# Dense units of the output projection shifted to the later turns of a GLA loop

## The chip, the cores and the metric

The kernel runs on one core of a Trainium2 chip. The metric is the device time of one execution in microseconds. A core has a matrix engine (TensorE, PE in the profile), a vector engine (VectorE, DVE), a scalar engine (ScalarE, ACT), GpSimd (POOL) and SyncE (SP), which issues most of the transfers. They run their own instruction streams and meet through semaphores.

## The reference

One inference step of a small hybrid decoder, for 1024 prompt tokens and 32 sample tokens (8 sequences of 4), model width 1024. Layer 0 is the one that matters here:

```python
p = rmsnorm(x, g_norm) @ w_in              # q, k, v, g, a_lr, u
o, s_gla_new = gla_chunked(q, k, v, log_a, s_gla)      # 4 heads, dk 64, dv 128
o = rmsnorm(o, g_head) * silu(g)
y5, ... = s5_scan(u, ...)
z = gelu(y5); z = z * sigmoid(z @ w_glu + b_glu)
mix = concatenate([o, z]) @ w_out          # rows of o, rows of z
x = x + mix
```

`gla_chunked` is a gated linear attention: inside a chunk a masked score matrix with decays, times the values; between chunks a state per head that decays and takes up keys times values. Then come an MLP, a second layer with a gated recurrence, another MLP and a final norm. Everything is float32.

## The kernel before

All activations lie with channels on the 128 partitions and the T = 1056 tokens in the free dimension. A float32 product is made from three passes over high and low parts (`PASSES`: high x high, low activation x high weight, high activation x low weight), each a 128x128 weight load and a product of 352 columns. Weights are streamed: a raw tile comes by DMA into `WR` (2 buffers), ACT writes the high part to `WH` (`hi`, line 1033), DVE the low part to `WL` (`lo_w`, line 1526), 4 slots each.

The output projection of layer 0 is split into the half fed by z (weights `ez0` to `ez3`), which is ready when the GLA loop starts, and the half fed by o (`eo0` to `eo3`), which needs the result of the loop. The half of z is cut into 24 **units**: unit u is row block u // 3 of the output and token third u % 3, twelve products of 352 columns (`z_unit`, line 795). DVE adds each one to the residual (`z_add`, line 1898), whose part SP loads from `in_x_t` into one of three places of `LA` and stores to `xz_scratch` after the addition (`load_xs`, line 463, and the loop at line 473). Two PSUM banks take the units in turn, so unit u waits until unit u - 2 has been read (`ez_read`), and every sixth waits for a new weight.

The GLA loop runs over 16 **turns**: two pairs of heads (p = 0, 1), eight chunks of 128 tokens each. On PE a turn `it` has these parts:

- **front** of turn it + 1 (`gla_front`, line 757): the transpose of a key block (line 762) and eight score products of 32 columns (line 768), which need the key blocks `KX` from DVE and the key transpose before it copied by ACT (`KTR`).
- one dense unit, `z_unit(it)`.
- **back** of turn it (`gla_back`, line 772): the product with the carried state (line 779, left out for the first chunk of a pair), the scores with the values (line 783), and keys with values for the new state (line 791). It needs the masked scores `SC` of DVE.

A matrix product in plain float32 shows as two instructions in the trace.

On DVE a turn is: `SC`, the key blocks of turn it + 2 (`key_blocks`, `KX`), the addition of a unit, the update of the state `S` after the back, and in turns 0 and 2 to 5 a step that prepares the second pair (`pair_blocks`, `pair_queries`, `pair_keys`, `pair_carried`, `pair_key_ends`, lines 1929 to 1939). On ACT a turn copies `KTR` and the outputs of the back; after turns 1 and 3 it computes the exponentials of the second pair. In turns 7 and 12 ACT and DVE convert the weights `eo0` and `eo1` once units 0 to 5 and 6 to 11 are done.

After turn 15 the sample tokens follow, with very small products (lines 829, 836, 847) between units 16, 17 and 18, then the head norms and units 19 to 23. The order of every engine's stream is written out by hand; nothing is scheduled at run time.

Of the kernel before, what the change touches and what calls it, by code (L numbers as in the profile page):

```python
# [81 lines left out]
def index(names):  # L82
    return {name: n for n, name in enumerate(names)}
# [6 lines left out]
for _n in range(1, KT):  # L90
    ODD_W += [f"gate{_n - 1}"] + ([f"xb{_n + 2}"] if _n + 2 < KT else [])
ODD_W.append(f"gate{KT - 1}")
STREAM = index(["u0", "u1", "u2", "u3", "q0", "g0", "q1", "k0", "g1", "k1", "g2", "g3", "alr",
                "v0", "v1", "v2", "v3", "glu0", "glu1"] + [f"ez{j}" for j in range(KT // 2)]
               + [f"eo{j}" for j in range(KT // 2)]
               + [f"mlp0_{n}" for n in range(MLP_TILES)]
               + ODD_W
               + [f"outo{m}" for m in range(KT)] + [f"mlp1_{n}" for n in range(MLP_TILES)])
# [2 lines left out]
POOL_LOADS = 27  # L101
ORDER = (6, 7, 4, 5, 2, 3, 0, 1)
UNITS = KT * 3


_odd = ["xb0", "xb1"]
# [39 lines left out]
def trunk_kernel(nc, x_t, w_stream, par_d, par5_d, cst_d, w_a2, w_ri, st_gla, odd_lru, odd_conv,  # L146
# [8 lines left out]
    with ExitStack() as ctx:  # L155
        def sem(name):
            return ctx.enter_context(nc.semaphore(name))
# [94 lines left out]
        def z_bank(u):  # L252
            b = ms[:, 1, :] if u % 2 else glb[:, 4, :] if u < 20 else ms[:, 0, :]
            return b[:, 0:CH]
# [60 lines left out]
        ez_done, ez_read = sem("ez_done"), sem("ez_read")  # L315
# [25 lines left out]
        def cols_of(c):  # L341
            return slice(c * CH, (c + 1) * CH)
# [15 lines left out]
        def split_wait(eng, n, per=0):  # L358
            eng.wait_ge(w_ready, per + (n + 1))
# [23 lines left out]
        def _(sp):  # L383
# [79 lines left out]
            def load_xs(u):  # L463

                if u >= 3:
                    sp.wait_ge(xz_out[(u - 3) % 2], 16 * ((u - 3) // 2 + 1))
                sp.dma_start(XS[:, cols_of(u % 3)], x_t[ORDER[u // 3]][:, cols_of(u % 3)]).then_inc(xs_in[u % 3], 16)
# [4 lines left out]
            load_xs(1)  # L472
            for u in range(UNITS):
                if u == 12:
# [6 lines left out]
                sp.dma_start(xz_scr[ORDER[u // 3]][:, cols_of(u % 3)], XS[:, cols_of(u % 3)]).then_inc(xz_out[u % 2], 16)  # L481
                if u + 2 < UNITS:
                    load_xs(u + 2)
# [8 lines left out]
            for e in range(2):  # L492
                sp.wait_ge(xz_out[e], 16 * UNITS // 2)

# [49 lines left out]
        def _(pe):  # L544
            def mm(out, lhs, rhs, start, stop):
                return pe.matmul(out, lhs, rhs, start=start, stop=stop)  # L546
# [210 lines left out]
            def gla_front(it):  # L757
                p, c, b = it // NGC, it % NGC, it % 2
                pe.wait_ge(pair_ready, p + 1)
                if it >= 1:  # L760
                    pe.wait_ge(kt_ready, it)
                pe.transpose(ms[:, 0, 0:P], EE[p][:, c * GC:(c + 1) * GC], ident).then_inc(kt_done, 1)
                pe.wait_ge(kx_ready, it + 1)
                if it >= 2:
                    pe.wait_ge(sc_ready, it - 1)
                for i in range(NBL):
                    at = (c * NBL + i) * 2 * BL
                    last = pe.matmul(glb[:, b, i * 2 * BL:(i + 1) * 2 * BL], KX[:, b, i * GC:(i + 1) * GC],  # L768
                                     QM[p][:, at:at + 2 * BL], start=True, stop=True)
                last.then_inc(sc_done, 1)  # L770
# [24 lines left out]
            def z_unit(u):  # L795

                j, c = u // 3, u % 3
                n, col = STREAM["ez0"] + j // 2, j % 2 * 512
                if u == 0:
                    pe.wait_ge(xl_done, SPLIT["o"])  # L800
                if u % 6 == 0:
                    split_wait(pe, n)
                if u >= 2:
                    pe.wait_ge(ez_read, u - 1)
                for k in range(4):
                    for i, (w, x) in enumerate(PASSES):
                        last = mm(z_bank(u), w[:, n % SLOTS, col + k * P:col + (k + 1) * P], XOPS[x](4 + k)[:, cols_of(c)],
                                  k == 0 and i == 0, k == 3 and i == 2)
                last.then_inc(ez_done, 1)
# [44 lines left out]
            for it in range(2 * NGC):  # L854
                if it + 1 < 2 * NGC:
                    gla_front(it + 1)
                z_unit(it)
                gla_back(it)
            sample_scores()
            z_unit(16)  # L860
# [146 lines left out]
        def _(act):  # L1007
# [23 lines left out]
            def hi(n, loads=0):  # L1031

                if n < POOL_LOADS:
                    act.wait_ge(w_first[n % RAW], 16 * (n // RAW + 1))
                else:
                    act.wait_ge(w_in[n % RAW], loads + 16 * ((n - POOL_LOADS) // RAW + 1))
                act.activation(WH[:, n % SLOTS, :], WR[:, n % RAW, :], ACT.Copy).then_inc(w_hi, 1)  # L1037
# [248 lines left out]
            def pair_rest(p):  # L1286

                act.wait_ge(pair_sums, 2 * p + 2)
                act.activation(EX[p], EX[p], ACT.Exp).then_inc(pair_exps, 1)
# [28 lines left out]
            def read_kt(it):  # L1318
                act.wait_ge(kt_done, it + 1)
                if it >= 2:  # L1320
                    act.wait_ge(kv_done, it - 1)
                act.activation(KTR[:, it % 2, :], ms[:, 0, 0:P], ACT.Copy).then_inc(kt_ready, 1)

            read_kt(0)
            for it in range(2 * NGC):
                p, c, b = it // NGC, it % NGC, it % 2
                if it + 1 < 2 * NGC:
                    read_kt(it + 1)
                act.wait_ge(o_done, it + 1)

                act.activation(Q[:, p, c * GC:(c + 1) * GC], glb[:, 2 + b, 0:GC], ACT.Copy)
                act.activation(K[:, p, c * GC:(c + 1) * GC], glb[:, 2 + b, GC:2 * GC], ACT.Copy).then_inc(o_read, 1)

                if it == 1:
                    pair_decays(1)
                if it == 3:
                    pair_rest(1)
                if it in (7, 12):
                    act.wait_ge(ez_done, 6 if it == 7 else 12)
                    hi(STREAM["eo0"] + (it == 12))  # L1340
            act.wait_ge(so_done, 1)
            four = glb[:, 2, 0:128].rearrange("p (a e n) -> p a e n", a=2, e=2)
            act.activation(Q[:, :, SEQ:T], four[:, :, 0, :], ACT.Copy)
# [11 lines left out]
            for first in (0, 2):  # L1355
# [8 lines left out]
                if first == 0:  # L1364
                    for h in (2, 3):
                        head_square(h)
                        head_hi(h - 2)
                    act.wait_ge(ez_done, UNITS)
                    hi(STREAM["eo3"])
# [106 lines left out]
        def _(dve):  # L1476
# [3 lines left out]
            def tt(out, a, b, op):  # L1480
                return dve.tensor_tensor(out, a, b, op)  # L1481
# [44 lines left out]
            def lo_w(n, per=0):  # L1526

                dve.wait_ge(w_hi, per + (n + 1))
                tt(WL[:, n % SLOTS, :], WR[:, n % RAW, :], WH[:, n % SLOTS, :].bitcast(F32), ALU.subtract)\
                    .then_inc(w_ready, 1)  # L1530
# [367 lines left out]
            def z_add(u):  # L1898

                bank = z_bank(u)  # L1900
                row = XS[:, cols_of(u % 3)]
                dve.wait_ge(xs_in[u % 3], 16 * (u // 3 + 1))
                dve.wait_ge(ez_done, u + 1)
                tt(row, row, bank, ALU.add).then_inc(ez_read, 1)
# [5 lines left out]
            for it in range(2 * NGC):  # L1910
                p, c, b = it // NGC, it % NGC, it % 2
                dve.wait_ge(sc_done, it + 1)
                if it >= 2:
                    dve.wait_ge(o_done, it - 1)
                tt(SC[:, b, :].rearrange("p (e i n) -> p i e n", e=2, n=BL),
                   glb[:, b, 0:2 * GC].rearrange("p (i e n) -> p i e n", e=2, n=BL),
                   over(tri.unsqueeze(2), [P, NBL, 2, BL]), ALU.mult).then_inc(sc_ready, 1)
                if it + 2 < 2 * NGC:
                    key_blocks(it + 2)
                z_add(it)  # L1920
                dve.wait_ge(kv_done, it + 1)
                if c == 0:
                    dve.tensor_copy(S[:, p, :], glb[:, 5, 0:P]).then_inc(s_ready, 1)
                else:
                    dve.wait_ge(s_ready, it)
                    stt(S[:, p, :], S[:, p, :], gs[p][:, 4, c:c + 1], glb[:, 5, 0:P], ALU.mult, ALU.add)\
                        .then_inc(s_ready, 1)

                if it == 0:
                    pair_blocks(1)  # L1930
                if it == 2:
                    dve.wait_ge(qm_zero, 1)
                    pair_queries(1)
                if it == 3:
                    pair_keys(1)
                if it == 4:
                    pair_carried(1)
                if it == 5:
                    pair_key_ends(1)
                if it in (7, 12):  # L1940
                    lo_w(STREAM["eo0"] + (it == 12))
            dve.wait_ge(sm_done, 1)
            dve.wait_ge(o_done, 2 * NGC)
            tt(SC[0:32, 0, 0:128].rearrange("p (e n) -> p e n", e=4), glb[0:32, 0, 0:128].rearrange("p (e n) -> p e n", e=4),
# [392 lines left out]
```

## Time and profile before

| | us |
|---|---|
| median of 3 runs | 2349.11 |
| lowest and highest run | 2340.26, 2349.56 |
| the profiled execution's own time | 2353.24 |
| its span in the trace | 2351.4 |
| GLA loop, first product to last back | about 330 to 421 |

The profile is that of one execution. Its times are microseconds from the start of the span. The loop is under 4% of the span, so the page's totals say little of it; the views used below are cut to the loop. PEclk is the granted clock of PE as a share of full speed; it has the two levels 0.50 (1.2 GHz) and 1.00 (2.4 GHz), and a stretch in between holds both.

### The profile page before, as it was taken

To read this page: it belongs to the slowest core of one execution; us is meant where nothing else is said; L and a number is where in the kernel's file an instruction comes from. 1 tells how busy PE (TensorE), PEld (TensorE's weight loads), DVE (VectorE), ACT (ScalarE), POOL (GpSimd) and SP (SyncE) were. 2 spreads that over 40 slices of the span, in tenths; PEclk is the share of its full clock that TensorE was granted. 3 is DMA by queue.
4 is the path that set the end of the run, shared out by engine and by line. 5 is a ranking of instruction groups with operands and counts; after the bars stand their busy time and mean duration, and the time that the engine had idled before them with its cause. 6 is when DMAs were issued, how large, how long until landed. Compare 5 with 4: busy or idle time off the path is not lost.

```text
span 2351.4 us, 32438 instructions
## 1 busy us (share of the span) xinstructions
PE 2281.7 (97%) x13986; PEld 2212.8 (94%) x13986; DVE 1197.8 (51%) x1331; ACT 647.3 (28%) x700; POOL 23.1 (1%) x39
## 2 busy tenths in 40 slices
PE   7999989999999999999999998999999999999997
PEld 7988679899999999999999887999999999999996
DVE  8776557464334434443448766544443443444344
ACT  5223532342111111111115545333112111111113
POOL 0000000000000000000000000000000000000001
PEclk9999979799999999999999999999999999999999
DMA  4334213331111111111111111111111111111102
GB/s 167 108 103 122 94 62 106 119 116 44 54 45 45 36 54 45 45 53 45 37 44 48 41 41 47 42 45 45 37 54 45 45 45 44 45 45 54 45 27 74
DMA packets 59257, 141.69 MB, mean 60 GB/s; under 512 B 6368, under 2 KB 30512, under 8 KB 59184
## 3 DMA queue, kind: packets, MB, share of 16 engines
q1 hardware_dynamic: 52848, 122.84, 15.5%
q0 software_dynamic: 3888, 14.16, 1.8%
q10 hardware_dynamic: 2448, 3.64, 0.4%
q8 instruction: 56, 0.92, 0.2%
q14 instruction: 17, 0.14, 0.0%
HBM read 121.08 MB, written 19.53 MB: 60 GB/s over the span
## 4 chain that ended last, share of the span: by engine, by line
PE 89%; DVE 6%; ACT 3%; issue 1%; DMA 1%; SPq 0%; ACTq 0%; DVEq 0%; POOLq 0%
PE acc L546 83%; PE ms L546 2%; DVE TT L1481 1%; PE acc L768 1%; ACT TT L1146 0%; DVE XP L1481 0%; DVE XL L1484 0%; ACT L1146 0%; DVE WL L1481 0%; PE acc L847 0%; DMA y_scratch<-G 0%; PE acc L783 0%; DMA WR<-in_w_stream 0%; DMA VH<-y_scratch 0%; PE ms L599 0%
## 5 line engine op out<-in xcount | busy, mean ns | idle before, releaser
L546 PE MATMUL acc<-XH,WH 128*128 128x352 f32 x2608 | 857.3, 329 | 37.7 <-ACT TT L1146 14.1
L546 PE MATMUL acc<-XH,WL 128*128 128x352 f32 x2608 | 844.7, 324 | 0.0
L546 PE MATMUL acc<-XL,WH 128*128 128x352 f32 x2608 | 842.5, 323 | 0.0
L546 PEld LDWEIGHTS acc<-XH,WH 128*128 128x128 f32 x2608 | 493.9, 189 | 50.2 <-issue 32.6
L1481 DVE TENSOR_TENSOR X<-X,acc 128x1056 f32<-128x1056 f32 (+1 forms) x288 | 343.2, 1193 | 386.2 <-PE acc L546 386.2
L546 PE MATMUL acc<-HH,WH 128*128 128x352 f32 x1536 | 496.6, 323 | 1.4 <-DVE X L1481 1.4
L546 PEld LDWEIGHTS acc<-XL,WH 128*128 128x128 f32 x2608 | 497.0, 191 | 0.0
L546 PE MATMUL acc<-HH,WL 128*128 128x352 f32 x1536 | 495.9, 323 | 0.0
L546 PE MATMUL acc<-HL,WH 128*128 128x352 f32 x1536 | 495.3, 322 | 0.0
L546 PEld LDWEIGHTS acc<-XH,WL 128*128 128x128 f32 x2608 | 493.7, 189 | 0.0
L1037 ACT ACTIVATE WH<-WR 128x1024 fp32r<-128x1024 f32 x179 | 184.9, 1049 | 619.7 <-PE acc L546 554.1
L1484 DVE SCALAR_TENSOR_TENSOR TT<-acc,RS 128x1056 f32<-128x1056 f32 x64 | 80.5, 1258 | 419.1 <-PE acc L546 410.3
L546 PEld LDWEIGHTS acc<-HH,WH 128*128 128x128 f32 x1536 | 288.4, 188 | 3.1 <-issue 1.7
L546 PEld LDWEIGHTS acc<-HL,WH 128*128 128x128 f32 x1536 | 288.4, 188 | 1.3
L546 PEld LDWEIGHTS acc<-HH,WL 128*128 128x128 f32 x1536 | 288.6, 188 | 0.0
L1379 ACT ACTIVATE HH<-TT 128x1056 fp32r<-128x1056 f32 x64 | 69.6, 1087 | 584.5 <-DVE TT L1484 584.5
L1481 DVE TENSOR_TENSOR WL<-WR,WH 128x1024 fp32r<-128x1024 f32 x179 | 215.8, 1220 | 21.8 <-ACT WH L1037 21.3
L1481 DVE TENSOR_TENSOR HL<-TT,HH 128x1056 fp32r<-128x1056 f32 x64 | 80.3, 1255 | 72.4 <-ACT TT L1382 72.4
L1382 ACT ACTIVATE TT<-TT 128x1056 f32<-128x1056 f32 x64 | 68.4, 1069 | 0.0
L1044 ACT ACTIVATE TT<-X 128x1056 f32<-128x1056 f32 x24 | 25.9, 1078 | 75.0 <-DVE X L1481 75.0
L1481 DVE TENSOR_TENSOR TT<-TT 128x1056 f32<-128x1056 f32 x29 | 36.4, 1256 | 12.6 <-ACT TT L1044 12.2
L1484 DVE SCALAR_TENSOR_TENSOR XL<-X,par,XH 128x1056 fp32r<-128x1056 f32 x32 | 41.4, 1313 | 2.7 <-ACT XH L1047 2.5
(308 smaller groups left out, 1358.3 us busy)
## 6 DMA issues: line engine op xcount, KB each, us to landing
WR<-in_w_stream SPq DMA_DIRECT2D x152, 512.0 KB, 3.2
WR<-in_w_stream POOLq DMA_DIRECT2D x27, 512.0 KB, 4.1
X<-in_x_t SPq DMA_DIRECT2D x8, 528.0 KB, 10.2
LA<-in_x_t SPq DMA_DIRECT2D x24, 176.0 KB, 2.5
xz_scratch<-LA SPq DMA_DIRECT2D x24, 176.0 KB, 1.8
X<-xz_scratch SPq DMA_DIRECT2D x8, 528.0 KB, 5.5
out_y_t<-X SPq DMA_DIRECT2D x12, 352.0 KB, 2.4
u_scratch<-UR SPq DMA_DIRECT2D x4, 576.0 KB, 3.0
```

Source lines behind the costliest of these rows:

```text
L546: return pe.matmul(out, lhs, rhs, start=start, stop=stop)
L768: last = pe.matmul(glb[:, b, i * 2 * BL:(i + 1) * 2 * BL], KX[:, b, i * GC:(i + 1) * GC], QM[p][:, at:at + 2 * BL], start=True, stop=True)
L1037: act.activation(WH[:, n % SLOTS, :], WR[:, n % RAW, :], ACT.Copy).then_inc(w_hi, 1)
L1044: act.activation(TT[:, (i - 1) % 3 if i else 3, :], X[:, k, :], ACT.Square).then_inc(sq_done, 1)
L1379: act.activation(HH[:, slot, :], TT[:, u, :], ACT.Square).then_inc(h_sq, 1)
L1382: act.activation(TT[:, 2 + u, :], TT[:, u, :], ACT.Square).then_inc(h_sq, 1)
L1481: return dve.tensor_tensor(out, a, b, op)
L1484: return dve.scalar_tensor_tensor(out=out, in0=a, scalar=scalar, in1=b, op0=op0, op1=op1)
```

## The change

A table says which units each turn takes. Turns 0 to 4 have none; from turn 5 on one and two in turn, so that unit 15 is still done in turn 15. DVE's additions follow the same table. The conversions of `eo0` and `eo1` go to turns 9 and 13, since their slots of the weight buffer come free later.

```diff
+TURN_UNITS = [()] * 5 + [(0,), (1, 2), (3,), (4, 5), (6,), (7, 8), (9,), (10, 11), (12,), (13, 14), (15,)]
@@ PE, the loop
                 if it + 1 < 2 * NGC:
                     gla_front(it + 1)
-                z_unit(it)
+                for u in TURN_UNITS[it]:
+                    z_unit(u)
                 gla_back(it)
@@ ACT
-                if it in (7, 12):
-                    act.wait_ge(ez_done, 6 if it == 7 else 12)
-                    hi(STREAM["eo0"] + (it == 12))
+                if it in (9, 13):
+                    act.wait_ge(ez_done, 6 if it == 9 else 12)
+                    hi(STREAM["eo0"] + (it == 13))
@@ DVE
                 if it + 2 < 2 * NGC:
                     key_blocks(it + 2)
-                z_add(it)
+                for u in TURN_UNITS[it]:
+                    z_add(u)
                 dve.wait_ge(kv_done, it + 1)
...
-                if it in (7, 12):
-                    lo_w(STREAM["eo0"] + (it == 12))
+                if it in (9, 13):
+                    lo_w(STREAM["eo0"] + (it == 13))
```

## Rows read from the trace of the kernel before

**Rows 1.** The page, busy us of each engine with its share of the span

```profile
PE 2281.7 (97%) x13986; PEld 2212.8 (94%) x13986; DVE 1197.8 (51%) x1331; ACT 647.3 (28%) x700; POOL 23.1 (1%) x39
```

**Rows 2.** Busy time by stretch: window, length, engines, PEclk, DMA share, GB/s

```profile
320.40:330.30 9.90, 0.00 (x0) 0.00 (x0) 7.56 (x8) 2.98 (x3) 2.40 (x2) 0.66 0.17 53
331.80:338.70 6.90, 6.89 (x33) 6.89 (x33) 3.10 (x5) 0.28 (x1) 0.00 (x0) 0.50 0.10 33
338.70:344.10 5.40, 5.40 (x23) 4.84 (x23) 0.52 (x1) 0.45 (x2) 0.00 (x0) 0.50 0.00 0
344.10:365.30 21.20, 21.14 (x159) 19.48 (x158) 17.68 (x39) 7.72 (x18) 0.00 (x0) 1.00 0.22 69
371.00:420.90 49.90, 49.90 (x374) 46.50 (x372) 27.95 (x52) 8.58 (x32) 1.05 (x2) 1.00 0.38 126
420.90:425.90 5.00, 5.00 (x39) 4.44 (x37) 3.31 (x5) 0.18 (x2) 0.00 (x0) 1.00 0.32 100
425.90:445.80 19.90, 19.13 (x111) 17.96 (x110) 6.12 (x9) 4.74 (x6) 0.00 (x0) 0.50 0.10 30
```

**Rows 3.** Timeline of PE in turn 0: start, length, line, tiles, count

```profile
335.25 0.45 PE L762 MATMUL ms<-cst,TT 128*128 128x128 f32 x1
...
338.77 0.64 PE L546 MATMUL acc<-XH,WH 128*128 128x352 f32 x1
...
342.43 1.06 PE L783 MATMUL acc<-SC,V 128*128 128x128 f32 x4
343.42 0.70 PE L791 MATMUL acc<-V,KTR 128*64 128x128 f32 x4
344.05 0.34 PE L762 MATMUL ms<-cst,TT 128*128 128x128 f32 x1
```

**Rows 4.** Timeline of PE, turn 2 and the ends of turns 4 and 5

```profile
349.58 0.33 PE L762 MATMUL ms<-cst,TT 128*128 128x128 f32 x1
...
351.45 0.41 PE L546 MATMUL acc<-XH,WH 128*128 128x352 f32 x1
351.70 0.32 PE L546 MATMUL acc<-XL,WH 128*128 128x352 f32 x1
...
353.31 0.32 PE L546 MATMUL acc<-XH,WL 128*128 128x352 f32 x1
353.47 0.59 PE L779 MATMUL acc<-QI,S 128*128 128x256 f32 x2
...
354.81 0.33 PE L762 MATMUL ms<-cst,TT 128*128 128x128 f32 x1
...
365.26 0.33 PE L762 MATMUL ms<-cst,TT 128*128 128x128 f32 x1
...
370.95 0.33 PE L762 MATMUL ms<-cst,TT 128*128 128x128 f32 x1
```

**Rows 5.** Timeline of DVE: state update and next masked scores, turns 0, 2, 4

```profile
344.16 0.29 DVE L1923 COPY S<-acc 128x128 f32<-128x128 f32 x1 [0.90 <-PE acc L791]
...
347.67 0.42 DVE L1481 TENSOR_TENSOR SC<-acc,cst 128x256 f32<-128x256 f32 x1
...
354.93 0.35 DVE L1484 SCALAR_TENSOR_TENSOR S<-S,gs,acc 128x128 f32<-128x128 f32 x1 [0.67 <-PE acc L791]
355.19 2.67 DVE L1484 SCALAR_TENSOR_TENSOR QM<-Q,E 64x1024 f32<-64x1024 f32 x4
357.90 0.42 DVE L1481 TENSOR_TENSOR SC<-acc,cst 128x256 f32<-128x256 f32 x1
...
369.03 0.42 DVE L1481 TENSOR_TENSOR SC<-acc,cst 128x256 f32<-128x256 f32 x1
```

**Rows 6.** Timeline of PE after the loop: products of 8 columns

```profile
424.68 2.37 PE L836 MATMUL acc<-QM,SS 128*128 128x8 f32 x16
426.91 3.56 PE L836 MATMUL acc<-QM,LA 128*128 128x8 f32 x16
```

**Rows 7.** Timeline of ACT: the key transpose copied after the second pair's exponentials

```profile
353.82 0.26 ACT L1322 ACTIVATE KTR<-ms 128x128 f32<-128x128 f32 x1
```

**Rows 8.** The page, DMA issues: count, size of one, median us to landing

```profile
LA<-in_x_t SPq DMA_DIRECT2D x24, 176.0 KB, 2.5
```

## The prediction, made before the changed kernel was run

> **What bounds the kernel now.** I read the page's busy times first, then a table of busy time by stretch around the GLA loop, then the timeline of TensorE (PE) and VectorE (DVE) inside it. PE is busy for 97% of the span [rows 1], so the question is only whether the GLA loop keeps it fed. The table [rows 2] shows four stages. Before the loop (320.4 to 330.3 us) PE does nothing, and the granted clock drops to half. From 331.8 to 344.1 us PE is busy throughout but at a granted clock of 0.50, the 1.2 GHz level. From 344.1 to 420.9 us it is busy without a gap at 1.00, the 2.4 GHz level, while DVE has 17.7 of 21.2 us in the early turns and 28.0 of 49.9 us later. After 425.9 us the clock is 0.50 again for 19.9 us. The early turns are thus nearly full on both engines, but PE is the one with no idle time: the dense units fill exactly the time in which it would otherwise wait for DVE.
>
> A turn of PE has three parts. At the full clock [rows 4]: a front (one transpose, eight score products) from 349.58 to 351.45, 1.87 us; a unit from 351.45 to 353.47, 2.02 us; and a back (state, value and key products) from 353.47 to 354.81, 1.34 us. Sum 5.23 us. The products of a unit start every (353.31 - 351.70) / 10 = 0.161 us, so a second unit set beside a first adds twelve times that, 1.93 us. At half clock [rows 3]: a front 335.25 to 338.77, 3.52 us; a unit 338.77 to 342.43, 3.66 us; a back without the state product, 342.43 to 344.05, 1.62 us. Turn 0 has no state product. The others have it: its two instructions take 0.59 us at full clock, pipelined ends included [rows 4], so between nothing more and twice that, 1.18, at half clock. I take 0.9, nearer to the upper end because all of PE's other parts slow by 1.8 times or more: a back of 2.5 us.
>
> **What DVE puts between two backs.** In the first five turns DVE prepares the second pair of heads after its state update. From the end of a back on PE to the end of the masked scores SC, which the next back waits for, the trace gives: turn 0 to 1, 344.05 to 348.09, 4.04 us; turn 2 to 3, 354.81 to 358.32, 3.5 us; turn 4 to 5, 365.26 to 369.45, 4.2 us [rows 3 to 5]. Turn 3 to 4 has similar work (two instructions of 1.2 us and a small one) and I count 3.5 us; turn 1 to 2 has only the state update and SC, below 1 us.
>
> **The change part by part.**
> *Unit 0 leaves turn 0.* It ran at half clock in front of back 0, which waited for nothing else: the first back ends at 344.05 - 3.66 = 340.39. Gain 3.7 us.
> *Units 1 to 4 leave turns 1 to 4.* What is late next depends on the clock. Here is the step on which the forecast hangs. The clock stood at 0.50 through 6.9 us of fronts in which PE counts as 6.89 us busy, and rose only at 344.1, after a whole unit and a back [rows 2, 3]. It fell at 425.9, after five microseconds that held one unit and then products of 8 columns, with PE again busy throughout [rows 2, 6]. [...] Without units, turns 1 to 4 are fronts, backs and waits for DVE, and I take it that the clock stays at 0.50 until unit 0 has run in turn 5. Then the intervals between backs are the larger of a cold front (3.52) and DVE's step: 4.04, 3.52, 3.52, 3.52 us. With four backs of 2.5 us, back 4 ends at 340.39 + 14.60 + 10.0 = 364.99. In the trace it ends at 365.26 [rows 4]. Nearly all of the 3.7 us is lost again, though four units were taken out of these turns.
> *Turn 5 with unit 0.* A cold front and unit, 3.52 + 3.66 = 7.18 us, hide DVE's 4.2; with the back of 2.5 it ends at 374.67 against 370.95 [rows 4]: 3.7 us behind. If the clock rises by the end of the unit, the back takes 1.34 us and it is 2.5; if it rises one front and one unit later, 1.65 + 1.64 us come on top, 7.0.
> *Five more units in turns 6 to 15.* From 371.0 to 420.9 PE is busy for 49.9 of 49.9 us at clock 1.00 and DVE for 28.0 [rows 2]. Nothing there can hide a unit on PE: five times 1.93 = 9.7 us in full. DVE's additions for them go into time in which it waits.
> *Waits and queues that move.* In a turn with two units the second addition follows the first on DVE, and the state update stands behind both; but its own trigger, the back, comes after both units on PE, so it isn't held. SP's chain (store a part of the residual, then load the one two further on) gets two requests at a time. A load lands in 2.5 us after issue [rows 8], is issued after the store of the unit two before, and is needed one turn later, at least 5.2 us; the cost is zero while this cover stands, and at most a landing, 2.5 us for each of five pairs, if it doesn't. The transfers that SP issues at unit 12 (sample states, gates) shift by a turn; one of them is three times the size of that load, estimated at 7.5 us, and has over two turns until it is needed. The conversions of the first two eo weights on ACT and DVE move from turns 7 and 12 to 9 and 13, each behind the units that free the slot: they wait for units already done, and their loads on POOL's queue have tens of microseconds. Zero each; nothing is saved either, since they lay beside PE before too.
>
> **Sum.** 3.7 + 9.7 = 13.4 us, with 12.2 and 16.7 as ends for the moment of the rise. What follows the loop is a chain of PE and moves along. The profiled execution took 2353.24 us, 4.1 above the median of 2349.11. So 2366.6 for such an execution, and 2362.5 for the median.
>
> A rule that would speak otherwise: the Trainium skill (TensorE: Matmul & The Clock Gate, "The HAM clock gate") says that the throttled state is the resting one and sustained matmul activity releases it. Read plainly, back-to-back fronts would release it, and the first rival would follow. The rows show 6.9 us of them at 0.50.
>
> **The rivals.**
> *The clock rises early and holds without units (not slower).* It decides from back 1 on: if that back, the densest piece, lifts the clock and the light turns hold it, the fronts take 1.87 us and DVE sets the pace. The intervals are then 4.0, 1.9, 3.5, 3.5 and in turn 5 the 4.2 us of DVE (front plus unit, 3.9, hidden), with five backs of 1.34: 340.4 + 17.1 + 6.7 = 364.2 against 370.95. That gives back 6.7 of the 9.7 us: plus 3.0, 2352 us. ACT's exponentials for the second pair end with KTR at 353.82 [rows 7], 4.2 us after the second back's end at 349.58; the third front after them would be held for about 1 us, hidden behind DVE. For it: the backs are dense. Against it: [rows 2, 3, 6]. For a turn without a unit to beat the old one, both must hold at once.
> *The light stretch after the loop comes out otherwise.* The clock fell 5 us after the loop. 16 products of 8 columns took 2.37 us before and 3.56 after the fall [rows 6]. If the fall came after the stretch of 19.9 us, up to a third, 6.6 us, would be saved: 2362.5 - 6.6 = 2356. The runs of before spread over 9 us, so such differences occur in the same program. The change doesn't act on it.
> *Late second addition or late rise.* The clock stays low into turn 6, 3.3 us more than the 3.7, or some pairs wait for transfers, 2.5 us each, two of them 5: 2366 to 2368.
> *It doesn't do what it says.* A unit in a later turn waits at its bank and the pairs come apart. Unit 2 needs the bank of unit 0, read a turn before, and so on for the others: unlikely, each such wait is hidden behind a front or costs its 1.87; two of them 2366.
>
> **How the numbers follow.** Forecast 0.60 at 2362.5; early clock 0.15 at 2352; light stretch 0.12 at 2356; late 0.10 at 2367; the last 0.03. The range 2350 to 2372 takes in the early clock below and the late rise above. 0.5%, about what a measurement of this kernel can tell from no change, is 11.7 us, a slow result from 2360.9 on. The forecast lies only 1.6 us beyond, so I leave over a quarter of its chance within: slower 0.43 + 0.10 + 0.03 = 0.56, same 0.14 + 0.11 + 0.16 = 0.41, faster 0.03; a gain of 11.7 us would need both the early clock and a tail at full clock, and even then the sum is only 3.0 - 6.6, a gain of 4 us; what I leave to it is half for causes not seen.
>
> **What would show it.** In the changed kernel: granted clock 0.50 from the start of the loop until the first unit, at about 369 to 373 us; fronts of 3.5 us in turns 1 to 5; back 4 ending near 365 and back 5 near 374.7; then turns of 5.2 and 7.1 us in turn at clock 1.00 with PE not idle; the loop ending 13 us later, near 434. Clock 1.00 before 355 us would make the forecast wrong in the direction of the first rival, idle PE time behind additions in the later turns in that of the third.

## The result and the profile after

The changed kernel takes 2364.66 us (median; 2363.24 to 2366.47), the one before 2347.99 us in the same comparison: ratio 1.0071, 95% interval 1.0054 to 1.0089. It is slower by 0.7%, as forecast: 2362.5 us was predicted, with the slower side likeliest. The forecast lies 2.2 us below the median. The difference itself, 13.4 us against 16.7, is 3.3 off; the three runs that the forecast started from had a median 1.1 us higher, 2349.11. The profiled execution took 2366.47 us with a span of 2364.7 us.

The page says as little as it did before; PE is at 97% again, with 13 us more of it (2295.0 against 2281.7 in [rows 1]) though it runs the same number of instructions:

```profile
span 2364.7 us, 32438 instructions
PE 2295.0 (97%) x13986; PEld 2225.1 (94%) x13986; DVE 1198.8 (51%) x1331; ACT 646.8 (27%) x700; POOL 23.2 (1%) x39
```

Same work with more busy time means slower instructions, so the next view is the table of busy time by stretch (window, length, engines, granted clock, DMA share, GB/s), the counterpart of [rows 2]:

```profile
319.40:329.50 10.10, 0.00 (x0) 0.00 (x0) 7.57 (x8) 3.14 (x3) 2.40 (x2) 0.69 0.15 52
331.00:338.00 7.00, 6.99 (x34) 6.99 (x34) 3.10 (x5) 0.28 (x1) 0.00 (x0) 0.50 0.10 36
338.00:365.00 27.00, 26.63 (x118) 23.01 (x119) 16.18 (x35) 8.31 (x20) 0.00 (x0) 0.50 0.00 1
365.00:374.30 9.30, 9.30 (x41) 8.90 (x39) 5.70 (x8) 0.46 (x3) 0.00 (x0) 0.50 0.05 18
374.30:434.00 59.70, 59.70 (x435) 56.14 (x432) 30.48 (x56) 8.62 (x32) 1.06 (x2) 1.00 0.42 133
```

The granted clock is 0.50 from the start of the loop to 374.3 us, where it was 1.00 from 344.1 on before. PE counts as busy for 26.63 of 27.00 us in the light turns: it doesn't wait for DVE, it is slow. From 374.3 on PE is full at 1.00 with the units that came later.

The timeline of PE (start, length, line, tiles, count, idle time before) gives each turn, against [rows 3, 4]. Line numbers are one higher than before.

```profile
337.97 1.20 PE L784 MATMUL acc<-SC,V 128*128 128x128 f32 x4
...
339.73 0.48 PE L763 MATMUL ms<-cst,TT 128*128 128x128 f32 x1
...
343.82 1.22 PE L780 MATMUL acc<-QI,S 128*128 128x256 f32 x2 [0.37 <-DVE SC L1483]
...
346.46 0.48 PE L763 MATMUL ms<-cst,TT 128*128 128x128 f32 x1
...
350.00 1.20 PE L780 MATMUL acc<-QI,S 128*128 128x256 f32 x2
...
352.61 0.48 PE L763 MATMUL ms<-cst,TT 128*128 128x128 f32 x1
...
364.97 0.48 PE L763 MATMUL ms<-cst,TT 128*128 128x128 f32 x1
...
368.51 0.64 PE L547 MATMUL acc<-XH,WH 128*128 128x352 f32 x1
...
372.17 1.05 PE L780 MATMUL acc<-QI,S 128*128 128x256 f32 x2
...
374.56 0.33 PE L763 MATMUL ms<-cst,TT 128*128 128x128 f32 x1
...
381.68 0.33 PE L763 MATMUL ms<-cst,E 128*128 128x128 f32 x1
...
386.91 0.33 PE L763 MATMUL ms<-cst,E 128*128 128x128 f32 x1
...
434.09 0.28 PE L817 MATMUL ms<-cst,TT 128*32 128x128 f32 x1
```

A front takes 346.46 to 350.00, 3.54 us; a back 350.00 to 352.61, 2.61 us. After front 0, the one wait for another engine in the whole loop is the 0.37 us before back 1. From 374.56 on, turns of about 7 us (the first 7.12, one of them 6.71) and of 5.23 us follow each other. The loop ends where the sample scores start (line 817). Counted from the first key transpose (329.59 us) it takes **104.50 us**; before the change it took 420.89 - 330.39 = **90.50 us**, and it repeats to 0.2 us in a second profile of each (below). I use this loop time for all kernels.

### The profile page after: what moved, and what is told of

Its sections match the earlier page's. It is cut to its first block, busy times and chain, and to the rows that moved or that the text cites. A ratio compares the mean times of both kernels' runs of the same rounds, so it can differ in the third digit from the quotient of the medians.

```text
span 2364.7 us, 32438 instructions
## 1 busy us (share of the span) xinstructions
PE 2295.0 (97%) x13986; PEld 2225.1 (94%) x13986; DVE 1198.8 (51%) x1331; ACT 646.8 (27%) x700; POOL 23.2 (1%) x39
## 4 chain that ended last, share of the span: by engine, by line
PE 91%; ACT 3%; DVE 3%; issue 1%; DMA 0%; SPq 0%; ACTq 0%; DVEq 0%
PE acc L547 84%; PE ms L547 3%; PE acc L769 1%; DVE TT L1483 1%; ACT TT L1148 0%; DVE XP L1483 0%; ACT L1148 0%; PE acc L784 0%; PE acc L780 0%; PE acc L792 0%; PE acc L848 0%; ACT WH L1039 0%; SPq L403 0%; DMA VH<-y_scratch 0%; PE ms L600 0%
## 5 line engine op out<-in xcount | busy, mean ns | idle before, releaser
L769 PEld LDWEIGHTS acc<-QM,KX 128*128 128x128 f32 x256 | 42.3, 257 | 1.3 <-DVE KX L1896 1.3
```

## The experiments

Ratios are to the kernel before, run beside each.

**Does a clock that has risen stay up without units?** (unit 0 stays in turn 0)

```diff
-TURN_UNITS = [()] * 5 + [(0,), (1, 2), (3,), (4, 5), (6,), ...]
+TURN_UNITS = [(0,), (), (), (), (), (1,), (2,), (3,), (4, 5), (6,), ...]
```

> The changed kernel, but unit 0 stays in turn 0; turns 1 to 4 have no unit, and the other fifteen follow from turn 5 on. This asks whether a clock that has risen stays up without units. Loop times run from the first key transpose to the end of back 15: 90.5 us before, 104.5 us changed. My theory (light turns don't hold the clock): the granted clock rises to 1.00 after unit 0 and back 0, about 14 us into the loop, and is at 0.50 again within two turns; turns 2 to 5 have fronts of 3.5 us; loop 101 to 105 us, total 10 to 14 us above before. Rival (a clock once up is held by fronts and backs, and DVE sets the pace): 1.00 throughout, idle PE time before the backs, four moved units of 1.93 us less 3.1 us of shorter turns, loop 95 us, total 5 us above before.

Measured: 2363.09 us, ratio 1.0063 (1.0048 to 1.0079); loop 106.14 us. Busy time by stretch:

```profile
331.20:345.60 14.40, 13.39 (x59) 12.57 (x59) 5.51 (x12) 1.20 (x5) 0.00 (x0) 0.50 0.11 38
345.60:349.00 3.40, 1.60 (x16) 1.49 (x15) 3.05 (x12) 0.08 (x1) 0.00 (x0) 0.98 0.21 55
349.00:379.60 30.60, 30.60 (x130) 27.12 (x130) 18.34 (x29) 8.18 (x20) 0.00 (x0) 0.50 0.02 7
```

The clock rose after unit 0 and back 0 and was down again after 3.4 us in which PE did one front and waited for DVE. In this kernel a light turn didn't hold the clock that had risen:

```profile
348.99 1.22 PE L780 MATMUL acc<-QI,S 128*128 128x256 f32 x2 [1.80 <-DVE SC L1483]
```

That product of back 1 already runs at half clock (1.22 us against 0.59 in [rows 4]). The rival is out; even my theory's 105 us was passed. The fall came at once, and two units now run at half clock, unit 0 in turn 0 and unit 1 in turn 5, where the changed kernel has one.

**Is it the clock, or the crowding of the later turns?** (idle products in turns 0 to 4)

```diff
+            def filler(bank, products, tiles):
+                split_wait(pe, STREAM["ez0"])
+                pe.wait_ge(xl_done, SPLIT["zg"] + tiles)
+                slot = STREAM["ez0"] % SLOTS
+                for i in range(products):
+                    w, x = PASSES[i % 3]
+                    k = i // 3 % tiles
+                    mm(bank, w[:, slot, k * P:(k + 1) * P], XOPS[x](4 + k)[:, 0:CH], i == 0, i == products - 1)
...
+                if not TURN_UNITS[it]:
+                    filler(z_bank(it), 12, 4)
                 for u in TURN_UNITS[it]:
                     z_unit(u)
```

> The changed kernel with twelve idle products in each of turns 0 to 4, in the unit's place and of its shape, whose result nobody reads. 60 products more than the changed kernel. My theory (what turns 1 to 5 lose is the clock): turns 0 to 5 run as before the change, at 1.00 from about 14 us into the loop, and five units of 1.93 us come on top later: loop 100.1 us, total 9.7 us above before, some 4 us below the changed kernel in spite of the added work. Rival (DVE or the crowded later turns are the cause, not the clock): the added products bring nothing, loop at least 104.5 us, total 13 us or more above before.

Measured: 2352.53 us, ratio 1.0023 (1.0013 to 1.0033); loop 99.94 us.

```profile
329.00:342.60 13.60, 12.62 (x54) 11.80 (x54) 4.46 (x7) 1.00 (x4) 0.00 (x0) 0.50 0.08 27
342.60:369.40 26.80, 26.68 (x198) 24.35 (x197) 21.49 (x43) 8.44 (x21) 0.00 (x0) 1.00 0.01 2
369.40:428.90 59.50, 59.50 (x433) 56.12 (x431) 30.66 (x57) 8.57 (x32) 1.06 (x2) 1.00 0.43 136
```

60 products more, and 4.6 us less in the loop than the changed kernel. The clock is up from 342.6 us, as before the change. Its turns 0 to 5 hold the same work as those before the change, so what is left over the loop of before, 9.44 us, is the price of five more units in the later turns: 1.89 us each. The rival (crowding alone) is out, since the later turns are as crowded as in the changed kernel.

**Do six products per turn do as well?** (six instead of twelve)

> As the changed kernel with idle products in turns 0 to 4, but six instead of twelve per turn. How much dense work does the clock want to stay up? My theory (half a unit is enough once it is up, since the back is dense too): the clock rises within the first two or three turns, PE is then no longer the bound and DVE's 3.5 to 4.2 us between backs sets the pace; loop 96 to 101 us, total 5 to 9 us above before. Rival (half a unit doesn't hold it): 0.50 in most of turns 1 to 5, each turn 1.8 us longer than in the changed kernel, loop 110 us or more, total over 18 us above before.

Measured: 2359.25 us, ratio 1.0035 (1.0022 to 1.0049); loop 99.48 us. The single times of this kernel lie from 2351.5 to 2361.1, so the ratio says less than the loop.

```profile
331.30:351.80 20.50, 19.52 (x85) 17.94 (x86) 9.88 (x25) 2.49 (x8) 0.00 (x0) 0.50 0.06 18
351.80:371.20 19.40, 18.43 (x137) 16.19 (x137) 16.05 (x26) 6.92 (x18) 0.00 (x0) 1.00 0.01 2
```

The timeline of PE in its turns 2 to 4:

```profile
351.09 0.48 PE L763 MATMUL ms<-cst,TT 128*128 128x128 f32 x1
...
355.69 0.33 PE L763 MATMUL ms<-cst,TT 128*128 128x128 f32 x1
...
359.26 0.70 PE L780 MATMUL acc<-QI,S 128*128 128x256 f32 x2 [0.49 <-DVE SC L1495]
360.70 0.33 PE L763 MATMUL ms<-cst,TT 128*128 128x128 f32 x1
364.21 0.70 PE L780 MATMUL acc<-QI,S 128*128 128x256 f32 x2 [0.43 <-DVE SC L1495]
365.65 0.33 PE L763 MATMUL ms<-cst,TT 128*128 128x128 f32 x1
```

With half a unit in each turn the clock stayed up once it had risen, though it rose 20.5 us into the loop, 7 us later than with whole ones (13.6). In turns 3 and 4, at full clock, DVE becomes the bound: PE waits 0.49 and 0.43 us for SC, and the turns take 5.01 and 4.95 us, against 5.23 with a unit. There the lighter turn wins 0.2 to 0.3 us for half a unit (0.95 us) taken out. In turn 2, which doesn't wait for DVE, it wins more: 351.09 to 355.69, 4.60 us, 0.6 less, though its start is still at half clock.

**Does the clock at the start matter by itself?** (60 idle products in the wait ahead of the loop)

```diff
+            s5_read_wait(pe, "ef3b")
+            filler(ms[:, 1, 0:CH], 60, 2)
             read_wait(pe, "glu2")
             read_wait(pe, "glu3")
...
-            s5_read_wait(pe, "ef3b")
             gla_front(0)
```

The function `filler` is that of the kernel with twelve idle products; one wait for a read bank moves ahead of it. On the changed kernel:

> The changed kernel with the same 60 idle products ahead of the loop. The clock is up when the loop starts and nothing dense follows until turn 5. My theory: it falls again within about two turns, and the rest of the light turns have fronts of 3.5 us; loop 97 to 101 us, total 6 to 11 us above before. Rival (fronts and backs hold the clock): 1.00 throughout, DVE sets the pace with 4.0, 1.9, 3.5, 3.5 and 4.2 us between backs of 1.34 us; loop 89 us, total 1 us below before.

Measured: 2354.10 us, ratio 1.0029 (1.0020 to 1.0038); loop 101.76 us, a little past my range of 97 to 101; the total is 5.9 us above before.

```profile
320.60:330.60 10.00, 9.46 (x60) 9.16 (x58) 7.60 (x8) 3.04 (x3) 2.40 (x2) 1.00 0.14 52
330.60:334.50 3.90, 2.71 (x22) 2.55 (x22) 3.16 (x6) 0.54 (x2) 0.00 (x0) 0.96 0.30 92
334.50:371.60 37.10, 36.74 (x160) 33.11 (x160) 22.73 (x45) 8.60 (x22) 0.00 (x0) 0.50 0.00 1
```

The loop starts at 1.00 and is at 0.50 after four microseconds: a front with a wait of 1.13 us inside it, and the start of the next. The rival's 89 us needed a clock that holds, and again it didn't. On the kernel before:

> The kernel before with 60 idle products of 352 columns in the 10 us in which PE waits ahead of the loop (one more bank is written, nothing else changed). My theory (the two fronts, unit 0 and part of back 0 are slow for the clock alone): granted clock 1.00 from the loop's start, fronts 0 and 1 take 1.9 instead of 3.5 us, unit 0 2.0 instead of 3.7; loop 85 us, total 5 us below before. Rival (the start is bound by DVE's key blocks and masked scores): loop 88 to 90.5 us, PE idle in front of them, total within 2 us of before.

Measured: 2340.07 us, ratio 0.9958 (0.9945 to 0.9972); loop 87.97 us. The loop won 2.5 us, not 5. That is at the edge of the rival's 88 to 90.5, but not for its reason, idle time of PE. The clock fell under the two fronts as well and rose at 340.6, after unit 0 and during back 0:

```profile
330.00:334.00 4.00, 2.87 (x25) 2.68 (x26) 3.26 (x6) 0.56 (x2) 0.00 (x0) 1.00 0.30 90
334.00:340.60 6.60, 6.60 (x27) 6.38 (x26) 1.66 (x3) 0.00 (x0) 0.00 (x0) 0.50 0.01 2
340.60:418.00 77.40, 77.14 (x572) 71.26 (x572) 51.17 (x98) 17.58 (x54) 1.05 (x2) 1.00 0.33 105
```

The total gained 8.1 us, more than the loop. The profile can't place the rest: it is of the slowest of the five executions (2345.91 us, with a median of 2340.07). What follows the loop took 1926.2 us in it and 1930.5 in the profile of before.

**Can one unit between the fronts hold it?** The same idle products, and unit 0 between fronts 0 and 1:

```diff
             gla_front(0)
+            z_unit(0)
             for it in range(2 * NGC):
                 if it + 1 < 2 * NGC:
                     gla_front(it + 1)
-                z_unit(it)
+                if it:
+                    z_unit(it)
```

> The kernel before with the 60 idle products ahead of the loop, and unit 0 set between front 0 and front 1 instead of after both. With the idle products alone the clock fell to 0.50 after 4 us of fronts and the loop took 88.0 us. Theory (it is the row of two fronts that lets it fall): with a unit between them the clock stays at 1.00 from the start to the end of the loop, loop 85 us, total 9 to 11 us below before. Rival (what fell was due to the pause before the fronts, or DVE bounds the start): loop 88 us as without the move, total 6 to 8 us below.

Measured: 2340.29 us, ratio 0.9965 (0.9951 to 0.9979); loop 86.39 us. The clock fell at 331.0, near the end of front 0 with its wait of 1.13 us, and was back at 334.4, within unit 0:

```profile
328.00:331.00 3.00, 1.87 (x15) 1.68 (x16) 2.67 (x4) 0.28 (x1) 0.00 (x0) 1.00 0.39 120
331.00:334.40 3.40, 3.40 (x14) 3.40 (x14) 1.78 (x3) 0.00 (x0) 0.00 (x0) 0.50 0.00 0
334.40:414.40 80.00, 79.75 (x596) 73.73 (x595) 51.71 (x99) 17.79 (x55) 1.05 (x2) 1.00 0.32 102
```

Between the two expectations. The stretch at half clock is half as long as without the move (3.4 against 6.6 us) and the loop 1.6 us shorter. In total it can't be told from the kernel without the move. Both beat both kernels of this case, by 0.35 to 0.4% against before.

**Is one light turn short enough?** (two units in every second turn, none between)

```diff
+TURN_UNITS = [(0,), (1, 2), (), (3, 4), (), (5, 6), (), (7, 8), (), (9, 10), (), (11, 12), (), (13, 14), (), (15,)]
```

> The changed kernel with another table: unit 0 in turn 0, then two units in every second turn (1, 3, 5 to 13), none between, unit 15 in turn 15. So a light turn never follows a light turn. Theory (two dense units and a back raise the clock, one light turn of 3 to 5 us can already let it fall, as fronts did after 4 us): granted clock going up and down through the loop, loop 95 to 110 us, total 5 to 20 us above before. Rival (one light turn is too short for the clock to fall, DVE costs 1.6 and 2.3 us in turns 2 and 4): 1.00 from about 14 us on, loop 94.4 us, total 4 us above before.

Measured: 2362.72 us, ratio 1.0062 (1.0047 to 1.0078); loop 108.77 us, the longest of all.

```profile
344.00:357.60 13.60, 12.34 (x96) 11.61 (x95) 10.86 (x29) 5.60 (x12) 0.00 (x0) 1.00 0.24 75
357.60:361.00 3.40, 3.40 (x13) 3.40 (x13) 1.43 (x3) 0.00 (x0) 0.00 (x0) 0.51 0.00 0
361.00:367.80 6.80, 5.33 (x41) 4.87 (x39) 4.45 (x8) 1.70 (x4) 0.00 (x0) 1.00 0.34 107
367.80:378.00 10.20, 10.20 (x41) 9.47 (x42) 6.53 (x10) 0.72 (x3) 0.00 (x0) 0.50 0.01 2
```

In the timeline of PE, light turn 4 shows why:

```profile
364.20 0.33 PE L763 MATMUL ms<-cst,TT 128*128 128x128 f32 x1
...
367.71 1.22 PE L780 MATMUL acc<-QI,S 128*128 128x256 f32 x2 [1.48 <-DVE SC L1483]
```

A front at full clock, 1.48 us of waiting for DVE, and the back is already at half clock; the units of the next turn are paid at the low clock before they raise it. Not all light turns do this: from 395.0 to 432.0 us the clock is 1.00 in this kernel, though turns 8, 10 and 12 are light. The wait alone doesn't tell them apart: the clock stayed up through the 0.74 us in turn 10 (before 410.69) and fell with the 0.73 us in turn 14 (before 432.44). What does stays open.

**The small part of the change alone** (conversions in turns 9 and 13)

```diff
-                if it in (7, 12):
+                if it in (9, 13):
```

> The kernel before with only the smaller part of the change: the conversions of eo0 and eo1 on ACT and DVE in turns 9 and 13 instead of 7 and 12. My theory: they lie beside PE in both places, loop 90.5 us, total within 2 us of before. Rival (the later conversions delay the eo2 and eo3 loads, which the head stage waits for): rest after the loop longer by 1 to 4 us, total up to 4 us above before.

Measured: 2346.52 us, ratio 0.9989 (0.9979 to 0.9998); loop 90.49 us. No cost.

**What comes after the loop.** Two kernels once more, for a second profile each:

> The kernel before once more, for a second profile. In the first profiles the loop alone differs by 14.0 us (90.5 to 104.5), but the medians by 16.7; and the rest after the loop took 1930.5 us before, 1930.6 changed, 1920.2 with idle products. My theory: the loop repeats to 0.3 us, and the rest differs between executions of one kernel by several us through the stretch at half clock that follows the loop. Rival: each kernel has its own rest after the loop, this one 1930.5 again within 1 us.

> The changed kernel once more. Theory: loop 104.5 us within 0.3, granted clock at 0.50 in turns 0 to 4 again, the rest after the loop different from 1930.6 by some us. Rival: the rest is 1930.6 again within 1 us, so it belongs to the kernel.

Measured: loops 90.48 and 104.35 us; from the loop's end to the last instruction 1927.1 (1930.5 in the first profile) and 1929.6 (1930.6). The loop repeats, so its 14.0 us belong to the change. The rest moved by 3.4 us between two executions of the kernel before, and by only 1.0 between those of the changed one, where I had expected some us. Most of the 3.4 us is one place far behind the loop, shown by one stretch in the first and in the second profile of before:

```profile
1470.00:1475.00 5.00, 5.00 (x22) 5.00 (x21) 1.29 (x2) 4.94 (x5) 0.00 (x0) 0.61 0.00 0
...
1470.00:1475.00 5.00, 5.00 (x34) 5.00 (x32) 1.26 (x1) 4.94 (x6) 0.00 (x0) 1.00 0.08 30
```

The same 24 products of 352 columns take 1467.99 to 1474.62, 6.6 us, in the one and 1469.16 to 1473.08, 3.9, in the other.

Over the profiles of all kernels the rest takes 1918.5 to 1934.5 us. The kernel with only the moved conversions had 1920.1, with the same instructions after the loop as before. Its light products against the first profile of before, [rows 6] and this row of it:

```profile
434.12 7.09 PE L847 MATMUL acc<-V,KX 32*64 32x128 f32 x64
```

and with moved conversions, the first row of [rows 6] and the same line:

```profile
425.52 1.95 PE L836 MATMUL acc<-QM,SS 128*128 128x8 f32 x16
...
434.39 4.00 PE L847 MATMUL acc<-V,KX 32*64 32x128 f32 x64
```

In the one the clock was 0.50 over this line, in the other 0.97 (434.2 to 437.8 us). From the loop's end to the first product of the half that o feeds it took 468.46 - 420.89 = 47.6 us in the one and 463.15 - 421.73 = 41.4 in the other, 6.2 apart. These are two different kernels. Where a kernel has two profiles the stage repeats: 47.57 and 47.59 us before, 47.59 and 47.58 changed. So no profile shows it to vary between executions of one kernel; and since the changed kernel has the moved conversions too, they alone don't make it short. To see whether the order could be used for it, I set units between the light products:

```diff
             sample_scores()
             z_unit(16)
             sample_outputs()
-            z_unit(17)
             sample_states(0)
+            z_unit(18)
             sample_states(1)
-            z_unit(18)
...
                 for p in range(2):
+                    if p == 1:
+                        z_unit(17)
                     pe.wait_ge(ss_in[p], 16)
```

The last lines are those of `sample_outputs`.

> The kernel before, with unit 17 set between the two halves of the sample outputs and unit 18 between the two halves of the sample states, after the loop; same work. This tries the light stretch after the loop by itself. Theory (light products let the clock fall there, so its length depends on how they stand against dense work): with dense units between them the clock stays up longer, the stretch at 0.50 is shorter than the 19.9 us of the first profile, total 3 to 8 us below before. Rival (the stretch is bound by DVE and transfers, or the clock falls anyway): within 2 us of before.

Measured: 2351.13 us, ratio 1.0006 (0.9991 to 1.0021). No gain, against the 3 to 8 us of my theory. In its profile the clock fell before the first of the moved units and stayed down longer than before (there 24.1 us, from 425.9 to 450.0), and the stage took 467.23 - 417.43 = 49.8 us:

```profile
417.50:422.50 5.00, 5.00 (x37) 4.44 (x38) 3.32 (x5) 0.11 (x1) 0.00 (x0) 0.99 0.31 104
422.50:449.00 26.50, 24.52 (x120) 21.27 (x120) 9.48 (x11) 5.76 (x7) 0.00 (x0) 0.50 0.23 80
```

Single units between light products didn't raise it here. Over all kernels the stage took 39.7 to 49.8 us; what decides whether the clock comes up there for a while stays open.

## Why the prediction was right, point by point

**The clock stays low without units.** This was the step that everything hung on, and it held: 0.50 up to 374.3 us. The kernels with unit 0 kept, with a high clock at the start, and with alternate turns show that it isn't only slow to rise: in these early turns it fell within one light turn. The kernels with twelve and six idle products per turn show that products set in the units' place bring it back.

**Unit 0 leaves turn 0.** Back 0 was to end 10.0 us after the loop's start (340.39 - 330.39); it ended 339.73 - 329.59 = 10.14 us after it.

**Turns 1 to 4.** Back 4 was to end 34.6 us into the loop and ended at 364.97 - 329.59 = 35.4. Over half of the missing 0.8 us is one term: I put a back with the state product at 2.5 us, from a bound of 1.62 to 2.80; it takes 2.61 to 2.64, four times 0.12 us by then. Back 0 has another 0.14. DVE's step to the end of SC was 4.04 us and measured 343.77 - 339.73 = 4.04, with PE starting 0.05 later.

**Turn 5.** 3.7 us behind were forecast; the loop stood 374.56 - 329.59 = 44.97 us in, against 370.95 - 330.39 = 40.56: 4.4 behind. The clock rose only as back 5 ended, inside the ends that I gave.

**Five units more.** 9.7 us forecast. From the end of back 5 to the loop's end it took 59.53 us against 49.94: 9.6. Nothing hid them, and neither SP's chain nor the second additions held PE up; no wait of PE after front 0 is longer than 0.37 us.

**The sum.** 13.4 us forecast for the loop, 14.0 measured. Backs 0 to 4 took 0.6 us more than was put, back 5, at whose end the clock rose, 0.1 less (374.56 - 372.17 = 2.39), fronts and the wait 0.2 more, the later units 0.1 less. The profiled pair differs by 13.3 us in span, as the changed one started its loop 0.8 us earlier. The medians differ by 16.7 us. The 2.7 us between are not the loop, and no profile places them: the stage behind the loop took 47.6 us in all four profiles of the two kernels. Why the lowest times lie further apart still (2340.26 and 2363.24 us) isn't settled.

**The rivals.** An early clock that holds: out. Its second half, that DVE would then set the pace, is right as far as it goes: with six products per turn DVE did, with turns of 4.95 us where 4.84 was worked out (3.5 + 1.34). The light stretch: it came out the same in both kernels (47.6 us), so it didn't enter this pair. That it can be shorter is shown by other kernels, 41.4 us with moved conversions. The 6.6 us worked out for it came near the 6.2 between those two by luck: the price was read from a group of 16 products (424.68 to about 427) that spans the fall at 425.9. Where the clock was still 1.00 such a group took 1.95 us, so at half clock (3.56) it takes 1.8 times as long, not 1.5. Late additions: not seen. On the rule of the Trainium skill (TensorE: Matmul & The Clock Gate, "The HAM clock gate") that sustained matmul activity releases the throttle: read plainly, it would have had the fronts release it. The trace doesn't agree with that reading: PE counts as busy for 6.99 of 7.00 us of fronts, and the clock stayed at 0.50. The measurement decides.

## What to carry to other kernels

Work that fills PE's waits for another engine isn't in the way: taken out, it shortens a turn by far less than it costs where it is put (here 0.2 to 0.3 us for 0.95 taken out of a turn that DVE bounds, 0.6 in one that it doesn't), and here, where the rest of the turn was small products, the clock went with it. Before moving dense products away from a stretch, ask what else in that stretch would keep the granted clock up, and read the clock column beside the busy share. Where PE waits for microseconds ahead of a dense stage, products that nobody reads can be worth their place: 60 of them in a wait of 10 us took 8 us off this kernel. Of these 2.5 are seen in the loop; where the others come from isn't shown.

## What the runs showed of the hardware

PE's busy share didn't tell what its clock would do. At 100% busy with fronts (products of 32 columns) the clock stayed at 0.50 (331.0 to 338.0 us in the changed kernel), and with PE busy for only 18.43 of 19.40 us, but a half unit of 352-column products in each turn, it stayed at 1.00 (351.8 to 371.2 us with six idle products). A fall came sooner than I had thought: after a front, 1.80 us of waiting and nothing else, at 349.0 us in the kernel that kept unit 0. And two executions of one kernel, with the same instructions, differ by 2.7 us over 24 products far behind the loop, through the clock of a few microseconds (0.61 against 1.00 over 5 us): 6.6 against 3.9 us.
